# Unread TensorE products between the steps of a mixture-of-experts routing

### What is the reference?

```python
def hierarchical_moe(x, w_grp, b_grp, w_exp_router, b_exp, w_gate, w_up, w_down):
    grp_logits = (xt @ w_grp).astype(jnp.float32) + b_grp
    g_idx = jnp.argmax(grp_logits, axis=-1)
    exp_logits = ((xt @ w_exp_router) + b_exp).reshape(n, N_GROUPS, EXPERTS_PER_GROUP)
    in_grp = jnp.take_along_axis(exp_logits, g_idx[:, None, None], axis=1)[:, 0]
    top_v, top_i = lax.top_k(in_grp, TOP_K)
    gates = jax.nn.softmax(top_v, axis=-1) * g_gate
    ...
    order = jnp.argsort(eid)
    ...
    def expert_block(args):
        xb, e = args
        h = jax.nn.silu(xb @ w_gate[e]) * (xb @ w_up[e])
        return h @ w_down[e]
    ys = lax.map(expert_block, (xs, blk_expert)).reshape(n_slots, D)
    out = jax.ops.segment_sum(ys * slot_w[:, None].astype(ys.dtype), slot_tok, num_segments=n)
```

### What was edited?

Three stages of the routing get extra products of `ones` and the identity into PSUM bank 3, whose result nobody reads. TensorE waits for a given step of VectorE's chain, does one to five of them, and waits for the next: 38 products over steps 1 to 26 ahead of the rank products, 7 at steps 28 and 29 ahead of the index products, 25 over steps 37 to 41 ahead of the first row transposes. `route_steps` only gives a name to the count of the chain, so that the 69 steps a layer are asserted.

```diff
         CHUNKS = {"L": 2, "M": 3, "H": 4}
+        ROUTE_STEPS = 69
+        IDLE_PRODUCTS = {"choice": [(n, 1 if n < 8 or n > 19 else 2) for n in range(1, 27)],
+                         "rank": [(28, 2), (29, 5)],
+                         "rows": [(n, 5) for n in range(37, 42)]}
...
+            def stay_busy(l, stage):
+
+                for step, products in IDLE_PRODUCTS[stage]:
+                    pe.wait_ge(rstep, ROUTE_STEPS * l + step)
+                    for _ in range(products):
+                        mm(ps[:, 3, 0:P], ones[:], ident[:])
+
             def ranks(l):
 
+                stay_busy(l, "choice")
                 pe.wait_ge(route_hot, l + 1)
...
                 mm(ps[:, 1, 0:NE], ones[:], before[:, TT]).then_inc(rank_ps, 1)
+                stay_busy(l, "rank")
...
+                stay_busy(l, "rows")
                 pe.wait_ge(route_done, l + 1)
                 rows(0, r0, 0)
                 rows(1, r0, 1)
...
+            route_steps = [0]
             merge_link = chain(mstep, [0])
-            route_link = chain(rstep, [0])
+            route_link = chain(rstep, route_steps)
...
             experts(0)
+            assert route_steps[0] == ROUTE_STEPS
             combine(0)
```

### What did one profiled run look like?

The page is one execution under the profiler, slowest core; times in us unless marked ns, Lnnn a source line. Parts: engine busy times, 40 slices in busy tenths (PEclk is TensorE's granted clock), DMA queues, the critical chain, the costliest instruction groups (busy, mean ns, idle before and its releaser), DMA issues.

```text
span 2228.5 us, 33495 instructions
## 1 busy us (share of the span) xinstructions
PE 2037.7 (91%) x13568; PEld 1041.8 (47%) x13568; DVE 769.8 (35%) x1697; ACT 423.8 (19%) x857; POOL 296.6 (13%) x381
## 2 busy tenths in 40 slices
PE   8999998795999999899798999989969999898995
PEld 5654747554444433343453555664534443333432
DVE  1133332646311211111462666562362111121125
ACT  0030302332000101000123444442111000010011
POOL 0000000052111111113000000003311111111134
PEclk9999999896999999999898999999969999999998
DMA  9105011615899999999630000030259999999976
GB/s 353 33 20 170 11 34 41 248 58 214 357 402 418 426 416 405 420 399 394 251 107 19 1 1 1 1 133 29 107 215 400 407 417 425 405 411 410 406 320 234
DMA packets 97882, 530.32 MB, mean 238 GB/s; under 512 B 21920, under 2 KB 45760, under 8 KB 73152
## 3 DMA queue, kind: packets, MB, share of 16 engines
q1 hardware_dynamic: 78432, 486.16, 54.3%
q0 software_dynamic: 19296, 41.99, 5.0%
HBM read 513.04 MB, written 38.45 MB: 247 GB/s over the span
## 4 chain that ended last, share of the span: by engine, by line
PE 66%; DMA 20%; DVE 7%; issue 4%; ACT 2%; SPq 0%; POOL 0%; DVEq 0%; POOLq 0%; ACTq 0%
PE banks L887 59%; DMA ring<-in_exp_w_gu 12%; DMA ring<-in_exp_w_down 5%; PE banks L1313 2%; PE banks L1107 2%; ACT arena L1432 2%; PE banks L983 1%; DMA group_results<-o_stage 1%; DVE neg_max L2162 1%; DVE arena L1804 1%; DVE arena L1712 1%; DVE arena L1809 1%; DVE ln_stats L1787 1%; DMA expert_out<-arena,scatter_idx 1%; PE banks L1075 1%
## 5 line engine op out<-in xcount | busy, mean ns | idle before, releaser
L887 PE MATMUL banks<-ring,arena 128*32 128x256 f32 (+4 forms) x7632 | 1219.0, 479 | 56.3 <-DMA ring<-in_exp_w_gu 20.2
L887 PEld LDWEIGHTS banks<-ring,arena 128*32 128x32 f32 (+2 forms) x7632 | 481.5, 131 | 737.2 <-issue 619.3
L887 PE MATMUL banks<-ring 128*128 128x512 f32 (+3 forms) x1232 | 341.0, 552 | 7.5 <-issue 5.9
L887 PEld LDWEIGHTS banks<-ring 128*128 128x128 f32 (+2 forms) x1232 | 169.9, 190 | 151.0 <-issue 140.5
L2006 DVE TENSOR_TENSOR arena<-arena,banks 128x384 f32<-128x384 f32 (+1 forms) x64 | 32.8, 512 | 559.0 <-ACT arena L1496 559.0
L825 POOL DMA_INDIRECT expert_out<-arena,scatter_idx x64 | 61.6, 963 | 755.0 <-DVE arena L2018 405.1
L1496 ACT ACTIVATE arena<-banks 128x384 f32<-128x384 f32 (+1 forms) x64 | 29.2, 457 | 689.8 <-PE banks L887 689.8
L887 PE MATMUL banks<-arena 128*64 128x65 f32 (+5 forms) x1480 | 112.1, 283 | 13.4 <-DMA arena<-in_mem_w_kv 6.7
L779 POOL TENSOR_TENSOR arena<-arena,ln_gb 128x1024 f32<-128x1024 f32 x19 | 44.6, 2349 | 568.8 <-ACT arena L1453 568.8
L887 PEld LDWEIGHTS banks<-arena 128*64 128x64 f32 (+2 forms) x1480 | 93.8, 159 | 34.2 <-issue 19.7
L1712 DVE CUSTOM_DVE_ANT_0 arena<-banks,arena 128x256 f32<-128x256 f32 (+1 forms) x160 | 54.1, 394 | 143.0 <-PE banks L887 129.0
(11 more groups left out here) (202 smaller groups left out, 1365.3 us busy)
## 6 DMA issues: line engine op xcount, KB each, us to landing
ring<-in_exp_w_gu SPq DMA_DIRECT2D x128, 2048.0 KB, 20.4
ring<-in_exp_w_down SPq DMA_DIRECT2D x64, 2048.0 KB, 25.1
ring<-in_x_t SPq DMA_DIRECT2D x6, 2304.0 KB, 16.5
moe_in<-arena POOLq DMA_DIRECT2D x16, 512.0 KB, 3.0
arena<-expert_out SPq DMA_DIRECT2D x16, 512.0 KB, 4.3
ring<-expert_out SPq DMA_DIRECT2D x16, 512.0 KB, 5.0
ring<-in_a_w_in SPq DMA_DIRECT2D x6, 1024.0 KB, 16.8
arena<-in_a_w_in SPq DMA_DIRECT2D x4, 1024.0 KB, 15.7
```

Source lines behind the costliest of these rows:

```text
L887: return nc.tensor.matmul(out, lhsT, rhs, start=start, stop=stop)
```

### How fast was the old version?

| what | value |
|---|---|
| time, median of 3 runs | 2233.5 us (2232.71 to 2233.74) |
| profiled execution: its time, its span | 2230.32 us, 2228.5 us |
| mean granted TensorE clock | 0.967 |
| TensorE busy | 2037.7 us (91%) |
| VectorE busy | 769.8 us (35%) |
| chain that ended last | PE 66%, DMA 20%, DVE 7%, issue 4%, ACT 2% |

### Faster or slower?

Change in run time: -0.6%.

| | before | after |
|---|---|---|
| median | 2233.5 us (2230.4 to 2233.97, 5 runs) | 2219.15 us (2217.67 to 2223.24, 5 runs) |
| ratio, 95% interval | | 0.994 (0.9929 to 0.9951) |
| span of the profiled execution | 2228.5 us | 2216.0 us |
| mean granted clock | 0.967 | 0.984 |

A forecast was written before the change was run, and what follows sets the result against it. The prediction took VectorE's chain of small steps, with TensorE's few products as links at 1.2 GHz, to set the routing time. 16 us gained over both layers, less some 2 us in layer 0, gave 2219.5 us, range 2214 to 2229.

The forecast's parts named there:

- what the low clock cost: Rank products, index products, row transposes and first gate and up products at 1.2 GHz: 7.8 to 8.2 us a layer to gain.
- the two groups together: Row transposes in each layer's routing: holding 2.4 GHz was to gain 0.9 us on each of two groups.
- delay the ranks by 2 us: Layer 0's choice: the 38 products fall behind until the clock rises, so the ranks start some 2 us late.
- 16 gained less 2 lost: Whole kernel: 16 us gained over both layers, ranks some 2 us late in layer 0, about 14 us saved.
- the shift: After the routing: expert weights wait for ring slots these products free, so the time gained should carry to the end.
- the feared case: Gaps keep the clock at 0.50: ranks 7 us later a layer, later products some 4 more, 2255 us; slower 0.07.

### Why was the prediction nearly right?

**The main cause.** The kernel went from 2233.5 to 2219.15 us because TensorE's own short links in VectorE's routing chain ran at a granted clock of 1.00 (2.4 GHz) instead of 0.50 (1.2 GHz). The sixteen index products fell from 7.09 to 3.79 us, the rank products from 2.34 to 1.18, eight row transposes from 1.94 to 1.07. The first expert's gate and up products, which had started at the low clock (mean 0.89 and 0.85 in the two layers), fell from 11.95 and 12.35 to 10.68. With the same waits but no products the index products ran at 0.50 again and took 7.06 us, and the kernel took 2233.53 us (ratio 1.0008, 0.9998 to 1.0018). So the products make the gain and the waits don't.

**Foreseen and measured: what the low clock cost.** The forecast read from the trace before that these groups ran at half clock and put 7.8 to 8.2 us a layer on them. They gave 7.0 in layer 0 (1.16 on the ranks, 3.30 on the indices, 1.29 on the transposes, 1.27 on the first expert) and 7.3 in layer 1 (1.17, 3.30, 1.18, 1.67). The row transposes were mis-sized: 1.8 us was expected on the two groups together, and 1.2 to 1.3 came, because the second group, which waited 1.14 us for VectorE before, now waits 1.56 us in layer 0 and 1.68 in layer 1 for the rows that the gather's DMA brings.

**Missed: where the added products cost time.** The forecast said that in layer 0 the 38 products would start at the low clock, fall behind and delay the ranks by 2 us, and it counted no delay in layer 1. It took this from the clock of one trace. In the profile after, both layers start at the full clock, and in both the ranks come 0.3 us later than before. The mechanism exists, though: one kernel left out only the products ahead of the transposes, which come later than the ranks of layer 0. In its trace the last router group of layer 0 ran in 1.60 us instead of 1.13, the same 76 records took 11.20 us instead of 9.75, and the ranks started 11.5 us after the router, where it was 10.1 with the whole change and 9.8 before; layer 1 lagged too (11.1). So a lag of 1.3 to 1.7 us against the kernel before came in an execution whose clock had fallen by the end of the router, and it isn't tied to layer 0. What makes the clock fall there in one execution and not in another stays open. The Trainium skill, on the page "TensorE: Matmul & The Clock Gate", Part 1, states that the number of slow products at the start of a kernel varies from run to run. The 9.75, 10.78 and 11.20 us for the same 76 records, at the start of a stretch inside the kernel, fit that.

**The sum, and some luck in it.** 14 us were forecast as 16 gained less 2 lost, and 14.35 came. That the two lie so close is partly luck. The groups gave 14.3 us, not 16, and the added products cost 0.8 over both layers, not 2: 0.3 a layer ahead of the ranks, and 0.2 ahead of the row transposes of layer 0. The two errors nearly cancel. The last router group of layer 0, slow in the trace before, adds 0.44 that the change didn't earn; with it the two routings with their first experts are 6.9 and 7.1 us shorter.

The spans of the two traces differ by 12.5 us: the profile after reached layer 0's last router group 1.4 us earlier, and some 2.9 us went again later, over both layers' later experts and the work between the layers. The forecast expected the shift to carry to the end. In layer 0 the lead stays at 8.33 us while the ring's weights suffice, and varies from 7.0 to 8.8 where the chain of waits passes through the ring's loads. The traces give no sign that this part of the lead is always lost, as the same stretches differ in all six profiled kernels: 512.7 to 514.1 us to that router group, 1048.5 to 1052.7 between the two routings with their first experts, 568.4 to 570.4 behind the second. The kernel that waits without products gains at most 0.6 us a layer in the routings, and it takes 1052.6 and 570.4 us for the last two, where the kernel after takes 1052.7 and 569.8. The five runs after spread over 5.6 us.

**The way in which it could have ended slower.** A clock that stays at 0.50 in spite of the products was the feared case (2255 us). It didn't occur: in the stretch of the choice the granted clock was 1.00 in the profile after. Where that stretch began low, in the kernel without the products ahead of the transposes, the clock rose within it (mean 0.75 and 0.78 in the two layers).

**The parts don't add up alone.** The products for choice and ranks without those ahead of the transposes gave 2224.36 us (ratio 0.9968); those ahead of the transposes alone gave 2231.19 (0.9997, 0.9986 to 1.0008), yet as the last of three they take the ratio from 0.9968 to 0.994. Alone they begin at the low clock, take 7.94 us instead of 6.41, and start the transposes of layer 0 1.5 us late, which eats half of the 3.1 us that the full clock gives back behind them. The other half shows in the trace and not clearly in the time. Nor is the step from 0.9968 to 0.994 shown to be theirs alone: in the trace without them half of the loss lies in slow router groups and late ranks.

### What carries over to other kernels?

When an engine's short links lie in another engine's chain, look at the granted clock in those stretches and not at the busy share: the time to win is the difference between the same group's durations at both levels, counted only where something waits for it. Products that nobody reads are cheap while the clock is up (76 records in 9.75 us of otherwise idle time delayed the next link by 0.3 us), but once the clock is down those in front of a link hold it up (11.20 us for the same records, and the link 1.7 us late), so start them before it falls and cover the gaps in a row. Don't price such a change by the clock of one trace at one place: where the clock falls differed between the traces here.

### What was unexpected of the hardware?

The clock at the end of the router, in an unchanged part of the program, differed between profiled executions: the last router group of 32 records took 1.57 us (before, layer 0), 1.13 (before, layer 1, and after, both layers), 1.60 and 1.93 (both layers without the products ahead of the transposes). No run here shows why. And the same 76 records took 9.75 us when they followed VectorE's steps, 8.75 back to back, and 11.20 and 10.78 when they began at the low clock.
